# Moving the mix of the two softmaxes of the longer row tiles from VectorE to GpSimd

### What is the reference?

```python
def diff_attend(q, k, v, mask, lam):
    s = jnp.einsum('bqhmd,bkhmd->bmhqk', q, k).astype(jnp.float32) * (HEAD_DIM ** -0.5)
    if mask is not None:
        s = jnp.where(mask, s, -jnp.inf)
    p = jax.nn.softmax(s, axis=-1)
    a = p[:, 0] - lam * p[:, 1]
    return jnp.einsum('bhqk,bkhe->bqhe', a.astype(v.dtype), v)
```

### Which lines change?

VectorE's one operation for the BIG mix, (e1 * cf) + e0, is taken out. GpSimd does e1 * cf in place and then adds it to e0, with a semaphore between the two. It does so right behind the factor of the same BIG tile, ahead of the factor of the SMALL tile. The SMALL mix stays on VectorE.

```diff
+        second_scaled = sem("a_second_scaled")
...
+                def mix_big(n):
+
+                    pool.wait_ge(cf_ready[BIG], n + 1)
+                    pool.tensor_scalar(weights_of(BIG, n, 1), weights_of(BIG, n, 1), factor(BIG, n), None, ALU.mult).then_inc(second_scaled, 1)
+                    pool.wait_ge(second_scaled, n + 1)
+                    pool.tensor_tensor(weights_of(BIG, n, 0), weights_of(BIG, n, 1), weights_of(BIG, n, 0), ALU.add).then_inc(mixed[BIG], 1)
+
                 for n in range(-2, PAIRS + 1):
                     if is_pair(n + 1):
                         ratio(BIG, n + 1)
+                        mix_big(n + 1)
                     if is_pair(n):
                         ratio(SMALL, n)
...
-                def mix(kind, n):
-
-                    dve.wait_ge(cf_ready[kind], n + 1)
-                    dve.scalar_tensor_tensor(weights_of(kind, n, 0), weights_of(kind, n, 1), factor(kind, n), weights_of(kind, n, 0),
-                                             ALU.mult, ALU.add).then_inc(mixed[kind], 1)
+                def mix_small(n):
+
+                    dve.wait_ge(cf_ready[SMALL], n + 1)
+                    dve.scalar_tensor_tensor(weights_of(SMALL, n, 0), weights_of(SMALL, n, 1), factor(SMALL, n), weights_of(SMALL, n, 0),
+                                             ALU.mult, ALU.add).then_inc(mixed[SMALL], 1)
...
-                    if is_pair(n + 1):
-                        mix(BIG, n + 1)
                     if out_at(n) is not None:
...
-                        mix(SMALL, n)
+                        mix_small(n)
```

### What did one profiled run look like?

How to read it: one execution, slowest core, us unless ns; L and a number is a source line. 1 busy time by engine, 2 the same in 40 slices (tenths; PEclk the granted TensorE clock), 3 DMA queues, 4 the chain that set the end, 5 groups by cost and what they waited for, 6 DMA issues and landing times. The chain is left out here.

```text
span 3498.9 us, 48783 instructions
## 1 busy us (share of the span) xinstructions
PE 3179.9 (91%) x17491; PEld 2581.9 (74%) x17492; DVE 1216.6 (35%) x1670; ACT 967.8 (28%) x1330; POOL 1035.3 (30%) x796
## 2 busy tenths in 40 slices
PE   8999999999999998988999957889989899898970
PEld 8999999999999975667888845546557565464740
DVE  4322222100111135883101153425244444343457
ACT  4000000000000024771101124445445545354452
POOL 3444444444344310224445523111111111111110
PEclk9999999999999999999999968999999999999995
DMA  4112111222222284215435538889797989979798
GB/s 154 55 57 67 55 55 55 69 69 64 88 89 64 80 310 149 69 43 198 146 118 168 160 128 268 334 332 382 275 392 276 398 307 348 391 282 393 288 371 361
DMA packets 312559, 691.88 MB, mean 198 GB/s; under 512 B 26599, under 2 KB 155191, under 8 KB 269746
## 3 DMA queue, kind: packets, MB, share of 16 engines
q1 hardware_dynamic: 258740, 585.75, 46.0%
q10 hardware_dynamic: 37163, 66.14, 5.0%
q0 software_dynamic: 16576, 38.90, 3.2%
HBM read 666.70 MB, written 87.43 MB: 216 GB/s over the span
## 5 line engine op out<-in xcount | busy, mean ns | idle before, releaser
L295 PE MATMUL p_z<-hT_hi,p_w_hi 128*128 128x384 f32 x2256 | 755.3, 335 | 2.4 <-DVE p_xs L432 2.4
L297 PE MATMUL p_z<-hT_hi,p_w_lo 128*128 128x384 f32 x2256 | 753.8, 334 | 0.0
L296 PE MATMUL p_z<-hT_lo,p_w_hi 128*128 128x384 f32 x2256 | 753.7, 334 | 0.0
L2145 DVE TENSOR_TENSOR e_w_lo<-expert_raw,e_w_hi 128x2048 fp32r<-128x2048 f32 x160 | 365.5, 2293 | 193.8 <-ACT e_w_hi L2013 192.9
L295 PEld LDWEIGHTS p_z<-hT_hi,p_w_hi 128*128 128x128 f32 x2256 | 423.5, 188 | 2.7 <-DVE p_xs L432 2.7
L296 PEld LDWEIGHTS p_z<-hT_lo,p_w_hi 128*128 128x128 f32 x2256 | 423.5, 188 | 0.0
L297 PEld LDWEIGHTS p_z<-hT_hi,p_w_lo 128*128 128x128 f32 x2256 | 423.5, 188 | 0.0
L277 POOL TENSOR_TENSOR p_w_raw<-p_w_raw,gain 128x1024 f32<-128x1024 f32 x96 | 182.3, 1899 | 670.3 <-issue 332.5
L2013 ACT ACTIVATE e_w_hi<-expert_raw 128x2048 fp32r<-128x2048 f32 x160 | 306.3, 1916 | 236.0 <-PE e_gu L1855 124.8
L1679 POOL COPY e_gather_idx<-e_table 128x2 int32 (+1 forms) x33 | 10.5, 318 | 825.9 <-PE e_t L1786 626.1
L283 POOL TENSOR_TENSOR p_w_lo<-p_w_raw,p_w_hi 128x1024 fp32r<-128x1024 f32 x96 | 237.7, 2476 | 7.7
(11 more groups left out here) (375 smaller groups left out, 4959.7 us busy)
## 6 DMA issues: line engine op xcount, KB each, us to landing
expert_raw<-w_ei SPq DMA_DIRECT2D x256, 1024.0 KB, 9.6
expert_raw<-w_eo SPq DMA_DIRECT2D x128, 1024.0 KB, 11.5
p_w_raw<-w_in SPq DMA_DIRECT2D x96, 512.0 KB, 3.9
m_w_raw<-w_out SPq DMA_DIRECT2D x64, 512.0 KB, 4.2
d_k<-cache_k SPq DMA_DIRECT2D x8, 2048.0 KB, 14.4
d_v<-cache_v SPq DMA_DIRECT2D x8, 2048.0 KB, 9.9
rows_back<-expert_rows SPq DMA_DIRECT2D x12, 1024.0 KB, 15.6
n_x<-x SPq DMA_DIRECT2D x9, 1024.0 KB, 5.0
```

The source lines that it names most:

```text
L295: pe.matmul(out, w_hi[:, k, :], x_hi[:, xk, cols], start=(k == 0), stop=False)
L296: pe.matmul(out, w_hi[:, k, :], x_lo[:, xk, cols], start=False, stop=False)
L297: mm = pe.matmul(out, w_lo[:, k, :], x_hi[:, xk, cols], start=False, stop=(k == KT - 1))
L2145: dve.tensor_tensor(w_lo[:, s, :], raw[:, r, :], w_hi[:, s, :], ALU.subtract).then_inc(lo_done[r], 1)
```

### What were the times without the change?

| what | value |
|---|---|
| median of 3 runs | 3503.54 us (3499.66 to 3503.87) |
| profiled execution, own time | 3500.58 us |
| its span | 3498.9 us |
| busy over the span: PE / DVE / ACT / POOL | 3179.9 / 1216.6 / 967.8 / 1035.3 us |
| prompt attention's pairs | about 1357 to 1590 us of the span |

### Did it help?

Slower: a run takes 1.6% more time than it did.

| | before | changed |
|---|---|---|
| median | 3503.11 us (3499.66 to 3503.87) | 3561.15 us (3557.34 to 3564.96) |
| ratio | | 1.0164 (95% interval 1.0152 to 1.0177) |
| profiled execution, its span | 3500.58, 3498.9 us | 3562.54, 3560.8 us |
| first BIG row maximum to first addition of the output projection | 1356.15 to 1654.1: 298.0 us | 1360.77 to 1713.6: 352.8 us |

What follows compares the result with a forecast made beforehand. TensorE's order of work was taken to lead the attention, with 27.6 us of gaps. Shorter tile 5 + squaring 7 + scalings 3 - VectorE's relief 5 = +10 us gave 3513 us, range 3492 to 3532.

Steps and rivals of the forecast that it cites:

- the price of the two passes on GpSimd: GpSimd's BIG mix at 1024 columns: 1.90 us two-input pass plus 1.04 us one-input pass, 3.2 us with two hand-overs.
- the longer tile can bear it: BIG tile's mix, now on GpSimd: it had ended 4.4 us before its first transposes, so it could come later.
- the price lies on the shorter tile: SMALL factor stands behind the BIG mix on GpSimd: 0.3 to 0.9 us on eight 1024-column pairs, about 5 us.
- the squaring would run beside the 256-column mix: In seven pairs GpSimd's squaring and VectorE's 256-column mix start together, about 1 us later each time: 7 us.
- The scalings, 3 us: GpSimd's scalings of finished heads in the attention may add 3 us.
- Relief of VectorE, 5 us: VectorE, freed of the BIG mixes, gives back about 5 us elsewhere in the attention, mostly in the later pairs.

### Why was the prediction right in direction and wrong in size?

It forecast a slower kernel, 3513 us with a range of 3492 to 3532; measured were 3561.15, so +58 us in place of +10.

**Main cause.** TensorE needs the mixed weights of the shorter (SMALL) tile of a pair soon after VectorE's row maxima. The mix of the longer (BIG) tile, now on GpSimd, is two passes of together 5.3 us at 1024 columns, where VectorE had needed 1.27 us, and GpSimd makes the SMALL tile's factor only behind them. TensorE's waits for the SMALL mix rose from 7.0 to 40.2 us. With that factor made by VectorE instead, the time went from 3561.2 to 3528.5 us: the queue is 32.6 of the 58 us. About half of the rest is a hold that shows once the factor comes early: VectorE's SMALL mix, with two SBUF inputs, then starts beside GpSimd's addition and ends only behind it. With the addition cut to a quarter of its columns on top of that, the pipelined steps of the attention (31, from one pair's row maxima to the next pair's) took 227.9 us in place of 239.7, against 216.9 in the kernel before: 11.8 of the 22.8 us that these steps still lost. The remaining 11 us stand in part beside GpSimd's squarings and scalings of finished heads, which hold the SMALL mixes too (one of 512 columns took 2.19 us beside a scaling); how the rest divides was not tried.

**The step that failed: the price of the two passes on GpSimd, the multiply above all.** The prediction took 1.04 us for a one-input pass over 1024 columns, from a cast. The multiply by a per-row factor took 2.84 us. It took 1.90 us for the two-input pass, from a squaring that reads one tile twice; the addition of two tiles took 2.35 us. So 3.2 us, with the hand-overs, became 5.3. With the multiply cut to 3/8 of its columns, 1.24 us, the kernel took 3523.5 us: that alone gave back 37.6 of the 58 us. (This and the 32.6 us of the queue overlap, as both bring the SMALL mix forward.) With the multiply at about the assumed price, then, the loss is 21.0 us against the runs of before beside it, inside the range and twice the +10 forecast; the sum would have been too small even so.

The Trainium skill, GPSIMD Engine Reference, section 4.1, calls GpSimd's one-input elementwise operations "roughly line-rate" and the two-input ones about 2x slower than VectorE. This trace agrees with the second (the addition alone took 2.35 us, where VectorE's whole mix of two tiles of the same size took 1.27 us), and not with the first for a multiply by a per-row factor: 2.84 us, longer than the addition. The measurement decides.

**That the longer tile can bear it: right.** Its mix ended 2.9 us before its transposes in the widest step, and in the whole stage TensorE's matmuls waited for it once, 2.1 us, and its weight loads twice, 2.9 us.

**That the price lies on the shorter tile: right, but mis-sized.** For the pairs with 1024 columns 5 us were forecast, 0.3 to 0.9 us each. The eight steps with a BIG tile of 1024 columns grew by 28.1 us; in the widest one VectorE sat idle 2.4 us for the factor and TensorE 2.8 us for the mix.

**That the squaring would run beside the 256-column mix: right, but mis-sized.** Those mixes went from 1.19 to 1.89 us in the mean. About 7 us were forecast; the steps with them grew by 20.5 us. That growth was gone with the SMALL factor on VectorE, so queue and hold are not told apart in it. The Trainium skill, SBUF — State Buffer, section "Who interferes with whom", says that VectorE instructions with two SBUF inputs contend with GpSimd instructions that read SBUF, through a shared port pair that it calls "an exclusive lock". The trace agrees where GpSimd runs a two-input pass: a mix of 0.74 us that began 0.50 us into an addition of 2.34 us took 2.39 us. It does not agree beside the multiply by a per-row factor: in the changed kernel a VectorE operation with two SBUF inputs, of 8 columns, took 0.17 us inside each of seven multiplies, as it does alone.

**The scalings, 3 us: about right.** Four of the steps with 512 SMALL columns hold a scaling; they grew by 4.0 us in the mean, three without one by 3.9 us. In the three other steps with a scaling the growth was 0.2, 0.9 and 1.1 us.

**What was left out: TensorE's clock.** In the attention the mean granted clock fell from 0.97 to 0.86 of the full 2.4 GHz, and the same instructions kept TensorE busy 24.7 us longer. That is not 24.7 us of the loss. When the waits of the changed kernel were filled with transposes that do nothing, the clock rose to 0.93 and the time stayed at 3557.0 us, since VectorE then waited longer for the SMALL factor from GpSimd's queue (32.3 us in place of 24.8). With the queue gone (SMALL factor on VectorE), filling the waits in the steps with 512 SMALL columns brought the clock from 0.93 to 0.99 and the time from 3528.5 to 3518.9 us; these steps fell from 76.9 to 66.9 us, against 57.0 in the kernel before. So about half of what these steps still lost came through the slower clock behind the wait.

**Relief of VectorE, 5 us: not seen.** VectorE's busy time in the stretch fell from 189.5 to 176.7 us only: the 32 mixes taken out had been 34.5 us, but the SMALL mixes grew from 29.2 to 43.8 us. Its waits for the SMALL factor rose from 1.1 to 24.8 us, and no kind of step became shorter.

### What carries over to other kernels?

Price a moved operation by a row of the same operation with the same operands on the new engine, not by another with as many inputs; a cast and a multiply by a per-row factor differed here by 2.7 times. Then ask what stands behind it in the new engine's queue, and which instructions elsewhere read SBUF at the same time: here the mix that was moved had 4.4 us of slack before its first reader, and the one that paid was a small mix that had not been touched. Growth of an engine's busy time at a lower clock is not yet a loss; whether it is, depends on who would be waited for without it.

### What did the runs show of the hardware?

- GpSimd's multiply of 128 x 1024 fp32 by a per-row factor takes 2.84 us, 1.24 us for 384 columns; the addition of two such tiles 2.35 us, a squaring 1.90 us, a cast 1.04 us.
- VectorE's mix, with two SBUF inputs and an SBUF output, that began while a GpSimd addition, squaring or scaling ran ended no sooner than 0.14, 0.28, 0.41 and 0.54 us behind it (128, 256, 384 and 512 columns; alone it takes 0.34, 0.48, 0.61 and 0.74 us). A cast, with one input, held it as well: beside one of 1.04 us the 384-column mix took 1.35 us and ended 0.41 us behind it, in the kernel before and in the changed one.
- The multiply by a per-row factor did not hold such operations to its end. In the changed kernel two VectorE operations of 8 columns with SBUF inputs ran inside each of seven multiplies: one took 0.41 us in place of 0.16, the other 0.17 us as always.
- VectorE operations with one tensor input from SBUF were not held. The factor of one column took 0.26 to 0.28 us wherever it was made on VectorE, beside multiplies and additions alike. The operation that makes the low part of a finished head, with one input in PSUM and one in SBUF, took 0.75 us both in the kernel before, where no GpSimd pass ran beside it, and in the changed kernel, where three of them began within 0.1 us of the start of an addition.
- In the changed kernel and in the one with the SMALL factor on VectorE, the granted clock of TensorE fell to 0.50 of the full one for some microseconds behind each wait of 2.15 to 3.97 us for the SMALL mix. In the latter it was 0.50 from 1431 to 1434 us and 0.54 from 1434 to 1438 us, behind a wait of 2.15 us, and eight BIG scores of 768 columns took 2.93 us against 1.56 us. With the same wait filled by transposes the clock stayed at 1.00 and they took 1.56 us. Behind shorter waits it went either way: behind three of 1.2 us, in the kernel with the shortened multiply, these scores took 2.93 us twice and 1.56 us once.
